# A two-layer encoder trunk on one core: the last quarter of layer 2's values moved from layer 2's mixers into the seventh quad of layer 1's experts

### What is the reference?

```python
for l in range(DEPTH):                     # DEPTH = 2
    u = rms_norm(h, norm_mix[l])
    ...                                    # three mixers on u: HGRN2, short convolution, latent attention (MLA)
    mixed = jnp.concatenate([o_a, o_b, o_c], axis=-1)
    h = h + mixed @ w_out[l]
    h = h + cross_attention(rms_norm(h, norm_cross[l]), rms_norm(mem, norm_mem[l]),
                            xa_wq[l], xa_wk[l], xa_wv[l], xa_wo[l])
    h = h + hier_moe(rms_norm(h, norm_ffn[l]), ...)   # 32 experts, 2 chosen for each row
return rms_norm(h, final_norm)
```

### What was edited?

`xv3` of layer 2 gets a place in quad 6 of layer 1 (the seventh quad): in the order of use behind the quad's last unit, in JOBS behind xv0, on TensorE as a whole behind the quad's down product. Its slot is freed behind the first up product of quad 7, and ScalarE copies it out behind the first half of quad 6's outputs. In layer 2's mixers its load, its three parts, its copy and its freeing are left out. Layer 1's own xv3 stays as it was. As `place_units` walks over a list that is one longer, units 42 to 47 (quad 7) change buffers too: before, ring, early, ring, early, early, early; after, early, ring, early, early, early, ring. The unit in the ring that is then the last waits for the slot of xv0. xv2 and layer 2's units from `in_fq` to `ukv` come one place later in the ring.

```diff
+ALSO_IN_QUAD = {6: "xv3"}
 NEXT_IN_QUAD, NEXT_BEHIND_LAYER = {2: "xk0", 3: "xk1", 4: "xk2", 5: "xk3", 6: "xv0", 7: "xv1"}, ["xv2"]
@@ units_in_use_order
         out += [(lay, q * UNITS_PER_QUAD + n) for n in range(ups, 6)]
+        if lay == 0 and q in ALSO_IN_QUAD:
+            out.append((1, ALSO_IN_QUAD[q]))
@@ units_of_quads
-            and next(q for q in NEXT_IN_QUAD if NEXT_IN_QUAD[q] == unit[1]) in quads]
+            and next(q for q in NEXT_IN_QUAD if unit[1] in (NEXT_IN_QUAD[q], ALSO_IN_QUAD.get(q))) in quads]
@@ RING_ORDER
-        RING_ORDER += [(1, name) for name in NEXT_BEHIND_LAYER + OTHERS]
+        RING_ORDER += [(1, name) for name in NEXT_BEHIND_LAYER + OTHERS if name not in ALSO_IN_QUAD.values()]
@@ JOBS
-JOBS += [(1, name, "A", 3) for name in NEXT_IN_QUAD.values()]
-JOBS += [(1, *job) for job in MIX_INPUTS[:3] + [("xv2", "A", 3)] + MIX_INPUTS[3:] + LAYER_JOBS[4:] + PLACES]
+JOBS += [(1, name, "A", 3) for q in NEXT_IN_QUAD for name in (NEXT_IN_QUAD[q], ALSO_IN_QUAD.get(q)) if name is not None]
+JOBS += [(1, *job) for job in MIX_INPUTS[:3] + [("xv2", "A", 3)] + MIX_INPUTS[3:] + LAYER_JOBS[4:] + PLACES
+         if job[0] not in ALSO_IN_QUAD.values()]
@@ TensorE, mixers
-                wait_unit(base, "xv3")
-                v3 = begin("xv3")
-                part_of_values("xv3", v3, lay, 0, 2)
+                if lay == 0:
+                    wait_unit(base, "xv3")
+                    v3 = begin("xv3")
+                    part_of_values("xv3", v3, lay, 0, 2)
                 after("mt5")
...
-                part_of_values("xv3", v3, lay, 2, 6)
+                if lay == 0:
+                    part_of_values("xv3", v3, lay, 2, 6)
                 for n in range(2):
                     block_sums(f"mss{n}", tb("blk64"), mqT[:, 4 + 2 * n:6 + 2 * n], "mla_osq", n + 1)
-                part_of_values("xv3", v3, lay, 6, 2 * KC).then_inc(pe_job, 1)
+                if lay == 0:
+                    part_of_values("xv3", v3, lay, 6, 2 * KC).then_inc(pe_job, 1)
 
                 pe.wait_ge(M["mixed"], in_layer(lay, "mixed", 3))
                 to_rows("out", uT, base, 0, 0, range(4, KC))
-                free_unit("xv3")
+                if lay == 0:
+                    free_unit("xv3")
@@ TensorE, experts
                     down(E, q, base, units_of(q, 4, 6), name if q + 1 != DRAIN else None, q + 1 != DRAIN)
+                    if lay == 0 and q in ALSO_IN_QUAD:
+                        fill_next(ALSO_IN_QUAD[q], base)
...
                 up(E, q, base, ups, freed(units_of(q - 1, 5, 6)[0][1]), (0,))
+                if lay == 0:
+                    free_unit(ALSO_IN_QUAD[q - 1], 1)
@@ ScalarE, mixers
-                keep_memory(lay, "xv3")
+                if lay == 0:
+                    keep_memory(lay, "xv3")
@@ ScalarE, experts
                     if q + 1 == QUADS:
                         second_outputs(E, q)
+                    if lay == 0 and q in ALSO_IN_QUAD:
+                        keep_memory(1, ALSO_IN_QUAD[q])
```

### What did one profiled run look like?

One profiled execution on the slowest core, in us unless ns is written; L12 is line 12 of the kernel. 1 busy time (PEld: TensorE's weight loads), 2 busy tenths in 40 slices (PEclk: granted clock), 3 DMA queues, 4 the chain that ended last, 5 costly groups with the idle time before them and its releaser, 6 DMA issues.

```text
span 921.0 us, 11861 instructions
## 1 busy us (share of the span) xinstructions
PE 848.0 (92%) x5064; PEld 560.9 (61%) x5064; DVE 286.8 (31%) x589; ACT 170.5 (19%) x395; POOL 15.0 (2%) x21
## 2 busy tenths in 40 slices
PE   7999999999999999789989999999999899777765
PEld 6888876689665466336546887766975644332411
DVE  2327577133253111001103666723123421110101
ACT  2201135412121000000003112442122200000003
POOL 0500000000000000000000000000000000000000
PEclk9999999999988999899999999999999899898998
DMA  9943344274647999999998444408664899999994
GB/s 355 380 183 103 137 183 183 80 295 176 268 181 319 427 425 428 430 425 426 428 426 351 157 160 183 187 1 312 260 274 182 336 429 424 428 428 428 426 427 191
DMA packets 23927, 272.67 MB, mean 296 GB/s; under 512 B 3008, under 2 KB 3392, under 8 KB 5952
## 3 DMA queue, kind: packets, MB, share of 16 engines
q1 hardware_dynamic: 22576, 270.50, 72.1%
q10 hardware_dynamic: 1296, 1.37, 0.5%
HBM read 270.81 MB, written 1.05 MB: 295 GB/s over the span
## 4 chain that ended last, share of the span: by engine, by line
PE 73%; DMA 18%; DVE 3%; ACT 2%; issue 1%; another core or an unknown queue 1%; PEld 1%; SPq 0%; DVEq 0%; PEldq 0%; ACTq 0%
PE bank L618 16%; DMA early<-in_expert_units 13%; PE bank L694 11%; PE bank L741 8%; PE bank L1048 6%; PE bank L775 4%; DMA ring<-in_expert_units 4%; PE bank L720 4%; PE bank L787 4%; PE bank L680 3%; PE bank L672 2%; PE bank L1078 2%; PE bank L1059 2%; PE bank L866 1%; PE bank L639 1%
## 5 line engine op out<-in xcount | busy, mean ns | idle before, releaser
L618 PE MATMUL bank<-uT,ring 128*128 128x256 f32 x480 | 107.0, 381 | 0.8 <-DVE uT L1605 0.8
L618 PEld LDWEIGHTS bank<-uT,ring 128*128 128x128 f32 x480 | 90.3, 190 | 14.1 <-DVE uT L1605 1.0
L741 PE MATMUL bank<-ring,xT 128*32 128x512 f32 x560 | 68.4, 629 | 13.7 <-DMA ring<-in_expert_units 13.7
L741 PE MATMUL bank<-early,xT 128*32 128x512 f32 x464 | 58.6, 644 | 23.6 <-DMA early<-in_expert_units 23.6
L787 PE MATMUL bank<-yy,states 128*128 128x512 f32 x128 | 62.8, 619 | 2.9 <-ACT yy L1508 1.4
L1048 PEld LDWEIGHTS bank<-uT,ring 128*128 128x128 f32 x512 | 57.8, 192 | 1.1 <-DVE uT L1605 0.5
L2069 DVE TENSOR_TENSOR hid<-hid,bank 128x256 f32<-128x256 f32 x16 | 6.7, 421 | 165.6 <-ACT hid L1498 165.6
L1048 PE MATMUL bank<-uT,ring 128*128 128x128 f32 x512 | 57.8, 275 | 0.0
L720 PE MATMUL bank<-sel,hn 128*128 128x128 f32 x448 | 54.0, 280 | 3.6 <-issue 3.6
L694 PE MATMUL bank<-ring,early 128*128 128x512 f32 x128 | 56.6, 592 | 0.0
L694 PE MATMUL bank<-ring,uT 128*128 128x512 f32 x128 | 55.9, 592 | 0.0
(11 more groups left out here) (309 smaller groups left out, 1015.4 us busy)
## 6 DMA issues: line engine op xcount, KB each, us to landing
ring<-in_expert_units SPq DMA_DIRECT2D x51, 2048.0 KB, 26.3
early<-in_expert_units SPq DMA_DIRECT2D x43, 2048.0 KB, 31.5
ring<-in_fixed_units SPq DMA_DIRECT2D x16, 2048.0 KB, 8.5
ring<-in_fixed_units SPq DMA_DIRECT2D x25, 1024.0 KB, 21.2
early<-in_expert_units SPq DMA_DIRECT2D x4, 1024.0 KB, 10.4
ring<-in_fixed_units SPq DMA_DIRECT2D x4, 512.0 KB, 4.3
ring<-in_fixed_units SPq DMA_DIRECT2D x2, 768.0 KB, 4.2
early<-in_mem_turned SPq DMA_DIRECT2D x2, 512.0 KB, 5.3
```

Of the source, the lines that this page charges most:

```text
L618: mm = pe.matmul(o[row0:row0 + m], w[:, c, c0:c0 + m], rhs[:, c], start=(c == 0), stop=(c == chunks - 1))
L741: mm = pe.matmul(bank[2][32 * e:32 * e + 32, :], xT[:, 2 * n + c, 32 * e:32 * e + 32], w[:, e, :, c], start=(n == 0 and c == 0), stop=(n = ...
```

### How long did it take before?

| | |
|---|---|
| median of 3 runs | 924.45 us (924.35 to 924.73) |
| the profiled execution | 922.84 us, of which the span is 921.0 us |
| TensorE matmul busy | 848.0 us (92% of the span) |
| TensorE weight load busy | 560.9 us (61%), beside the matmuls |
| VectorE busy | 286.8 us (31%) |
| ScalarE busy | 170.5 us (19%) |
| DMA | 272.67 MB, mean 296 GB/s |
| chain that ended last | TensorE 73%, DMA 18%, VectorE 3%, ScalarE 2% |

### Faster or slower?

The edit hardly moved the run time (+0.43%).

| | before | after |
|---|---|---|
| median of 20 runs each, on the same chips | 922.91 us (919.84 to 926.9) | 927.88 us (922.23 to 932.04) |
| ratio | | 1.0043, 95% interval 1.0028 to 1.0059 |
| the profiled execution | 922.84 us, span 921.0 | 927.87 us, span 926.1 |

The change makes the kernel slower by 4.0 us (2.6 to 5.4; the ratio applied to the median of before, as in all that follows). The forecast was + 3.6 us, 928.0 us, range 925.8 to 930.0. That 927.88 lies so close to 928.0 owes something to chance: the forecast was built on the median of three runs, 924.45, and over twenty the kernel before has 922.91. The difference of the medians is 5.0 us, so a base that was 1.5 us too high and an increase that was 1.4 us too low cancelled.

What follows compares the result with a forecast made beforehand. Loads were taken to bound both layers' late experts, with a full stream in layer 1's and spare DMA in layer 2's mixers. Seam + 3.8, mixers - 1.6, clock + 1.4 made + 3.6 us on 924.45: 928.0 us, range 925.8 to 930.0.

Steps and rivals of the forecast that it cites:

- The seam: Between quads 6 and 7 of layer 1: 6.9 us of added matmuls, less idle time, make TensorE 3.8 us later.
- no load behind it becomes late: Behind the seam loads land only 2.46 us later, TensorE is 3.8 us later, so loads in time stay so.
- The mixers: Layer 2's mixers: removing xv3's three pieces gives back 1.6 us of 6.9, 0.55 us each.
- The gap: Layer 2's mixers: TensorE stands idle 3.8 us between the block sums and the output product.
- The clock: Behind the mixers' last gap, over the output product: one fall of the granted clock, costing 1.4 us.
- The rival with a longer fall: Behind the mixers' gap the clock stays low twice as long or falls again: + 5.2 us, 929.7; chance 0.08.
- the case without a fall: The clock doesn't fall in the mixers' new gap: + 2.2 us, 926.6; chance 0.22.
- The sum: Whole kernel: + 3.8 - 1.6 + 1.4 = + 3.6 us, giving 928.0 us from the median of 924.45.
- A sign of being wrong: Wrong if the lag at layer 2's first expert differs from that at the run's end by over 1 us.
- one for one: Rest of layer 2: the stage waiting for loads from 800 us shifts by TensorE's lateness at its start.
- the seam hides nearly all of it: At the seam, idle time of 5 us or more absorbs the added matmuls: about 925.2 us; chance 0.07.
- Faster: Layer 2's mixers give back all 6.9 us, the output product starting over 3.8 us earlier: 921.4; chance 0.05.

Runs made afterwards that it cites:

- run 1: Changed kernel with 2, 4 and 10 thrown-away products where xv3's parts stood in layer 2's mixers; 1.0042 of the kernel before, + 3.9 us.
- run 2: Changed kernel with 7 thrown-away products in the mixers' last gap alone, ahead of the output product; 1.0014 of the kernel before, + 1.3 us.
- run 11: Changed kernel with thrown-away products in the mixers' last gap, the router's waits and the last quad; 0.9966 of the kernel before, - 3.1 us.
- run 3: Changed kernel without xv3's load and with 2 of its 16 products in quad 6; 1.0000 of the kernel before, 0.0 us.
- run 4: Changed kernel with xv3's load kept but 2 of its 16 products; 1.0051 of the kernel before, + 4.7 us.
- run 5: Changed kernel with xv3 two quads earlier, in the fifth quad (q = 4), nothing left out; 1.0037 of the kernel before, + 3.4 us.
- run 10: Kernel before with thrown-away products in the waits of layer 2's last quad alone; ratio 0.9966, - 3.1 us.
- run 8: Changed kernel with xv3 in the fifth quad, mixers' last gap and router's waits filled with thrown-away products; 0.9981 of the kernel before, - 1.8 us.
- run 9: Kernel before with thrown-away products in the router's waits and in the waits of layer 2's last quad; ratio 0.9947, - 4.9 us.

### Why was the prediction right, point by point?

- **The seam.** Forecast + 3.8, measured + 3.75 in four profiles with this seam (19.72 to 19.73 us in the changed kernel and runs 1, 2 and 11, against 15.97). That no load behind it becomes late held too: xv2 and in_fq show no wait, and quad 7's last unit, issued later in its new slot, none either.
- **The mixers.** Forecast - 1.6, measured - 1.66, in parts 0.64, 0.55 and 0.47 where 0.55 each was forecast. The gap was forecast at 3.8 us and is 3.58.
- **The clock.** This term was mis-sized: "I take one fall, at 1.4 us, between the two measured losses". Those two losses, 1.7 and 1.05 us, are what the first sixteen records behind a gap lost. The low clock outlasted them, as the next groups of the kernel before show:

```profile
382.42 2.74 PE L787 MATMUL bank<-yy,states 128*128 128x512 f32 x4
384.99 0.38 PE L759 MATMUL bank<-tab,hid 128*128 128x128 f32 x2
...
413.44 2.59 PE L787 MATMUL bank<-yy,states 128*128 128x512 f32 x4
415.86 0.38 PE L759 MATMUL bank<-tab,hid 128*128 128x128 f32 x2
```

Four such records take 1.82 us to the next group at full clock, and took 2.57 and 2.42 here, so these falls cost 2.5 and 1.6 us in all. The third, behind the gap of 3.60 us, cost 1.7. None was as cheap as 1.4, and that could be read before the change. All four profiles with the empty gap (the changed kernel, runs 3, 4 and 5) had the fall, and the product took 15.1, 13.6, 15.0 and 14.9 us against 12.0: 1.5 to 3.1 us lost, 2.6 on the mean. In three of the four the clock stayed low for some 6.8 us, nearly all of it over dense matmuls, and in run 3, with the least loss, for 3.4 us. The rival with a longer fall, to which I gave 0.08, is what most profiles show; the case without a fall, at 0.22, none. The Trainium skill, "TensorE: Matmul & The Clock Gate", section "Why this matters for your kernels", would have the clock fall behind every such gap; here it did, four times in four, and in none of the profiles with the gap filled.
- **The sum.** + 3.75 - 1.66 + 2.6 = + 4.7 by the profiles' mean, + 4.0 (2.6 to 5.4) by the runs, + 3.6 forecast. The difference of 0.7 between profiles and runs is within the interval. The profiles differ by several microseconds in things outside the change. Of the 2.0 us by which the kernel after reached the seam earlier, 0.9 were there ahead of layer 1's router (the same group starts at 260.95 and 261.89 us), and 1.1 come in the router's stretch, where the clock is low for 6.8 us after and 13.7 us before.
- **A sign of being wrong that came.** The prediction called itself wrong if the lag at layer 2's first expert differed from that at the end by over 1 us. Its first up product and TensorE's last group, before and after:

```profile
724.95 7.22 PE L741 MATMUL bank<-ring,xT 128*32 128x512 f32 x64
911.60 1.98 PE L787 MATMUL bank<-yy,states 128*128 128x512 f32 x4 [0.72 <-ACT yy L1513]
```

```profile
728.23 7.92 PE L745 MATMUL bank<-ring,xT 128*32 128x512 f32 x64
916.64 1.98 PE L791 MATMUL bank<-yy,states 128*128 128x512 f32 x4 [0.72 <-ACT yy L1526]
```

The lag is 3.3 us at the first and 5.0 at the second. Of the 1.8 us between, 0.7 come in that up product (7.92 us against 7.22) and 1.1 behind the last wait for a unit of the up product, where the clock is low for 6.8 us after and 3.4 before. The change touches neither place, and the low clock there differs as much between profiles of other kernels here, so I count it as the executions' own difference. But two profiles can't show that, and the shift "one for one" holds only between the two places: 4.0 us behind that up product, 3.9 at the last such wait.
- **The rivals.** That the seam hides nearly all of it: no, the idle time there is 2.95 us in the kernel before, and all of it was used. Faster: no, the output product starts 11.79 us behind the copies of turned probabilities, 1.66 and not 6.9 us sooner than before, and run 1 shows that the mixers' matmuls could be put back for nothing.

Why the tail's fill brought 3.1 us in run 10, when the kernel before shows one fall of 3.4 us there, worth at most half that, is answered by the other profiles: that execution had a lucky tail. In the ten profiles without the tail's fill the clock is at 0.50 in the last quad for 3.4 us (the kernel before and run 3) to 17 us (run 8), in the four with it not at all. What stays open is why the clock falls so differently from one execution to the next, and with it what one fall costs on the mean of many runs.

### What carries over to other kernels?

Matmuls that stand in a wait are nearly free, and taking them out turns them into idle time: price a removal by the chain on the other engines that they covered, here 1.66 us for 6.9. A load moved into a full stream costs its bytes over the stream's rate (2.45 us for 1 MiB), whatever the engines have to spare there, so idle time of TensorE in a stage that waits for loads is room for work whose data are already on the chip, not for work that brings its own. And an idle gap of TensorE ahead of dense matmuls can cost more than its length, here up to 3.1 us more for one of 3.58: if nothing useful fits into it, a few products thrown away, shorter than the gap, can pay (2.7 us in run 2).

### What was not expected of the hardware?

A gap of 3.58 us costs up to 3.1 us again behind it, at 0.50 of the clock for about 6.8 us, where gaps of 2.9 to 4.0 us in the kernel before had cost TensorE from nothing to 2.5. And useless matmuls on TensorE make the kernel faster in sum: 29 products, 12.5 us of work, take 4.9 us off in run 9, 0.5% of the whole.
